# Eighty instead of 64 tokens leave the dense expert products of a PEER layer

**Profile.** How to read it: one execution, slowest core, us unless ns; L and a number is a source line. 1 busy time by engine, 2 the same in 40 slices (tenths; PEclk the granted TensorE clock), 3 DMA queues, 4 the chain that set the end, 5 groups by cost and what they waited for, 6 DMA issues and landing times.

```text
span 1424.1 us, 22569 instructions
## 1 busy us (share of the span) xinstructions
PE 1396.8 (98%) x8225; PEld 1227.4 (86%) x8225; DVE 1204.0 (85%) x2671; ACT 586.9 (41%) x888; POOL 774.1 (54%) x541
## 2 busy tenths in 40 slices
PE   8999999999999999999999999999999999999998
PEld 4888877788899999999999999788888888888886
DVE  5787869767899979999996797888888888898987
ACT  4433144633434434555554443443433333333333
POOL 0230100014569996655657855487876776777760
PEclk9999999999999999999999999999999999999999
DMA  9872333225369998899999979999999999999993
GB/s 376 308 276 90 119 134 102 61 74 165 98 209 330 322 318 283 297 392 388 382 404 387 396 295 359 399 413 416 418 416 369 390 410 402 407 403 406 414 401 152
DMA packets 165061, 440.82 MB, mean 310 GB/s; under 512 B 14832, under 2 KB 63728, under 8 KB 164976
## 3 DMA queue, kind: packets, MB, share of 16 engines
q1 hardware_dynamic: 74048, 195.52, 37.2%
q0 software_dynamic: 51264, 186.67, 34.1%
q10 hardware_dynamic: 39664, 57.58, 10.8%
HBM read 398.40 MB, written 41.29 MB: 309 GB/s over the span
## 4 chain that ended last, share of the span: by engine, by line
PE 74%; DVE 10%; DMA 8%; ACT 3%; POOL 2%; issue 2%; SPq 1%; another core or an unknown queue 0%; ACTq 0%; DVEq 0%; POOLq 0%
PE ps L1979 23%; PE ps L1980 23%; PE ps L1981 23%; DMA blk_raw<-u_t 5%; DVE rows L1730 2%; PE ps L2386 1%; DMA rows<-u_nat,ids 1%; DVE ws_lo L1891 1%; DMA ada_w<-w_ada 1%; ACT ws_hi L1116 1%; PE ps L2325 1%; DMA rows<-u_nat,few_row_ids 1%; POOL rows L788 1%; PE ps L1996 1%; DVE one_plain L1855 0%
## 5 line engine op out<-in xcount | busy, mean ns | idle before, releaser
L1979 PE MATMUL ps<-vs_hi,coef_hi 128*128 128x512 f32 x768 | 299.0, 389 | 2.0 <-DVE coef_lo L1936 2.0
L1980 PE MATMUL ps<-vs_lo,coef_hi 128*128 128x512 f32 x768 | 298.8, 389 | 0.0
L1981 PE MATMUL ps<-vs_hi,coef_lo 128*128 128x512 f32 x768 | 298.8, 389 | 0.0
L1979 PE MATMUL ps<-hT_hi,ws_hi 128*128 128x320 f32 (+1 forms) x832 | 275.0, 331 | 3.6 <-DVE ws_lo L1891 2.3
L1981 PE MATMUL ps<-hT_hi,ws_lo 128*128 128x320 f32 (+1 forms) x832 | 269.9, 324 | 0.0
L1980 PE MATMUL ps<-hT_lo,ws_hi 128*128 128x320 f32 (+1 forms) x832 | 269.9, 324 | 0.0
L1730 DVE CUSTOM_DVE_ANT_0 rows<-rows,ps 128x1024 f32<-128x1024 f32 x192 | 226.4, 1215 | 26.5 <-DMA rows<-u_nat,ids 15.3
L823 POOL TENSOR_TENSOR vs_lo<-blk_raw,vs_hi 128x1024 fp32r<-128x1024 f32 x60 | 144.8, 2413 | 84.1 <-DVE coef_lo L1936 83.8
L788 POOL DMA_INDIRECT rows<-u_nat,ids x128 | 144.4, 1128 | 56.4 <-DVE sp_act L1730 26.7
L1170 ACT ACTIVATE vs_hi<-blk_raw 128x1024 fp32r<-128x1024 f32 x128 | 135.0, 1055 | 92.5 <-PE ps L1981 83.1
L1979 PEld LDWEIGHTS ps<-vs_hi,coef_hi 128*128 128x128 f32 x768 | 144.1, 188 | 32.8 <-DVE coef_lo L1936 2.8
(11 more groups left out here) (359 smaller groups left out, 2695.3 us busy)
## 6 DMA issues: line engine op xcount, KB each, us to landing
blk_raw<-u_t SPq DMA_DIRECT2D x128, 512.0 KB
blk_raw<-v_nat SPq DMA_DIRECT2D x128, 512.0 KB
g_dram<-g_buf ACTq DMA_DIRECT2D x124, 160.0 KB
grp_g<-g_dram ACTq DMA_DIRECT2D x31, 640.0 KB
w_dram<-w_stage SPq DMA_DIRECT2D x32, 512.0 KB
grp_w<-w_dram ACTq DMA_DIRECT2D x31, 512.0 KB
part_w<-w_ada POOLq DMA_DIRECT2D x24, 512.0 KB, 6.0
raw<-w_in SPq DMA_DIRECT2D x20, 512.0 KB, 6.2
```

Source lines behind the costliest of these rows:

```text
L1979: pe.matmul(o, lh, rh, start=start, stop=False, skip_group_check=True)
L1980: pe.matmul(o, lh, rl, start=False, stop=False, skip_group_check=True)
L1981: return pe.matmul(o, ll, rh, start=False, stop=stop, skip_group_check=True)
```

**Timings so far.**

- time, median of 3 runs: 1423.77 us (1423.36 to 1425.74)
- the profiled execution, its span: 1424.1 us
- TensorE busy: 1396.8 us, 98%
- VectorE busy: 1204.0 us, 85%
- GpSimd busy: 774.1 us, 54%
- ScalarE busy: 586.9 us, 41%
- transfers: 440.82 MB, mean 310 GB/s
- chain that ended last: TensorE 74%, VectorE 10%, transfers 8% (of U blocks 5%)
- TensorE's longest waits: spread weights evacuated by ScalarE 3.5 us, picks 2.4 us

**Reference program.**

```python
q = (h @ w_q).reshape(b, n, 8, 256)
s1 = einsum(q[..., :128], keys1); s2 = einsum(q[..., 128:], keys2)   # 128 keys each
v1, i1 = top_k(s1, 16); v2, i2 = top_k(s2, 16)
cand = (v1[..., :, None] + v2[..., None, :]).reshape(b, n, 8, 256)
top_v, top_i = top_k(cand, 16)
ids = take(i1, top_i // 16) * 128 + take(i2, top_i % 16)             # 8*16 = 128 picks a token
w = softmax(top_v)
act = einsum('td,tkd->tk', h, u[ids])
coef = w * gelu(act)                                                 # exact gelu
out = einsum('tk,tkd->td', coef, v[ids])
```

**Modification.** 80 tokens instead of 64 leave the products, which then have 304 columns. The 16 new ones are a second set: their picks are split over eight partition groups of 16 tokens, so they need 16 more gathers; their hidden rows are turned into the same PSUM banks once the first set's rows have been read. The spreading (38 steps of two multiplications a token, 10 of three) starts at block 44 instead of 48 and is laid evenly over 62 blocks. VectorE's lookups of the keys in the search go from f32 halves in PSUM to f16 of full width. Up to block 105 VectorE reads 90 gathered rows from block 44 on, and 21 after it; 65 stay in the V stage. One copy a block of V goes from VectorE to ScalarE, and one row is read ahead of the rests there. The diff, cut to its core:

```diff
 
-FEW = 64
-FEW_G = P // FEW
-FEW_J = PICKS // FEW_G
+FEW_SETS = (64, 16)
+FEW = sum(FEW_SETS)
+FEW_G = tuple(P // tokens for tokens in FEW_SETS)
+FEW_J = tuple(PICKS // groups for groups in FEW_G)
 NU = ND - FEW
 TOK_STEP = 8
 STEPS = ND // TOK_STEP
 FEW_STEP = NU // TOK_STEP
-PART_A = 48
+PART_A = 44
 EXP_AT = PART_A - 5
 REST_DVE = PART_A + 2
-PART_END = PART_A + FEW_STEP // 7 * 8 + FEW_STEP % 7
-FEW_AT = 111
+PART_SPAN = 62
+PART_END = PART_A + PART_SPAN
+FEW_AT = 110
 
 CHUNK = 64
...
 def spreads_after(b):
 
     if FEW_AT <= b < FEW_AT + STEPS - FEW_STEP:
         return FEW_STEP + b - FEW_AT
-    if not PART_A <= b < PART_END or (b - PART_A) % 8 == 7:
+    if not PART_A <= b < PART_END or share(FEW_STEP, b - PART_A, PART_SPAN) == 0:
         return None
-    return (b - PART_A) // 8 * 7 + (b - PART_A) % 8
+    return (b - PART_A + 1) * FEW_STEP // PART_SPAN - 1
 
 
...
-SEARCH_ROWS = ((0,) * 7, (0,) * 7, (2,) * 6 + (1,), (2,) * 6 + (1,))
-SEARCH_AT = ((17, 13), (30, 13))
+SEARCH_ROWS = ((0,) * 7, (0,) * 5 + (2, 2), (2,) * 6 + (1,), (2,) * 6 + (1,))
+SEARCH_AT = ((13, 2), (15, 11), (27, 11))
 EARLY_ROWS = 2
 FIRST_ROWS = sum(map(sum, SEARCH_ROWS)) + EARLY_ROWS
-FEW_FROM = FIRST_ROWS + 6
-U_ROWS = PICKS + FEW_J
-FEW_GELU, FEW_TURN, FEW_COEF = FEW_AT - 4, FEW_AT - 2, FEW_AT - 1
+FEW_GAP = 4
+FEW_FROM = (FIRST_ROWS + 6, FIRST_ROWS + 6 + FEW_J[0] + FEW_GAP)
+FEW_END = FEW_FROM[1] + FEW_J[1]
+U_ROWS = PICKS + sum(FEW_J)
+FEW_GELU, FEW_DIAG, FEW_TURN, FEW_COEF = FEW_AT - 4, FEW_AT - 3, FEW_AT - 2, FEW_AT - 1
 RES_W_AT = EB - 8
...
-    if b < PART_END:
-        return 3 if spreads_after(b) is None else 2
-    if spreads_after(b) is not None:
-        return 2
-    early = sum(act_rows(i) for i in range(PART_A, PART_END)) + STEPS - FEW_STEP
-    places = [i for i in range(PART_END | 1, EB, 2) if spreads_after(i) is None]
-    return share(U_ROWS - V_ACT - FIRST_ROWS - early, places.index(b), len(places))
+    places = [range(PART_A | 1, FEW_GELU, 2), range(FEW_GELU | 1, EB, 2)]
+    counts = [FEW_END - FIRST_ROWS, U_ROWS - V_ACT - FEW_END]
+    late = b >= FEW_GELU
...
-        due = 13 + 6 * k // 5 if k < FIRST_ROWS else max(first[-1], used[k] - 5)
+        due = 12 + 14 * k // 15 if k < FIRST_ROWS else max(first[-1], used[k] - 5)
...
+def turned_again():
+
+    return min(b for b in range(PART_A, EB) if FIRST_ROWS + sum(map(act_rows, range(PART_A, b))) >= FEW_FROM[0] + FEW_J[0])
...
                 else:
                     act.wait_ge(v_mm, b - V_RING + 1)
                 act.activation(vs_hi[b % V_RING][:], blk_raw[b % U_RING][:], ACT.Copy).then_inc(v_hi, 1)
+                if b == 0:
+                    act.wait_ge(w_evac, 2 * STEPS)
+                if b >= 2:
+
+                    act.wait_ge(coef_l, b - 1)
+                e = expert_block(b)
+                act.activation(coef[:, b % 2, NU:ND - CHUNK], w_stage[:, 0, e, NU - SENT_COLS:CHUNK], ACT.Copy)
+                act.activation(coef[:, b % 2, ND - CHUNK:ND], w_stage[:, 1, e, :], ACT.Copy).then_inc(coef_r, 1)
+                act.wait_ge(coef_r, 2 * b + 1)
                 act.wait_ge(coef_done, b + 1)
                 act.activation(coef_hi[:, b % V_RING, :], coef[:, b % 2, :], ACT.Copy).then_inc(coef_r, 1)
+
+            def move_ids(few, g):
+
...
-                step(dve.tensor_copy(cpf[:, 0, :], cp[:]), False)
-                step(dve.tensor_copy(cpf[:, 1, :], cp_at[:, 0, :]), False)
+                step(dve.tensor_copy(cpf, cp[:]), False)
+                step(dve.tensor_copy(place[:, 1, :, :], cp_at[:, 0, :].unsqueeze(2).broadcast_to([P, PICKS, 2])), False)
                 step(dve.tensor_copy(top_of, first[:, :, 0]), False)
                 step(dve.tensor_copy(ids_of, ti[k][:]))
-                step(dve.tensor_copy(tif[:, 1, :, :], ids_of[:, 1, :, :]), False)
-                step(dve.tensor_copy(tif[:, 0, :, 0:1], ids_of[:, 0, :, 0:1]), False)
-                step(dve.tensor_tensor(tif[:, 0, :, 1:TOPK], ids_of[:, 0, :, 1:TOPK], ti[k][:, 0, :, 0:TOPK - 1],
+                step(dve.tensor_copy(place[:, 0, :, :], cpf.unsqueeze(2).broadcast_to([P, PICKS, 2])), False)
+                step(dve.tensor_copy(key_of[:, 1, :, :], ids_of[:, 1, :, :]), False)
+                step(dve.tensor_copy(key_of[:, 0, :, 0:1], ids_of[:, 0, :, 0:1]), False)
+                step(dve.tensor_tensor(key_of[:, 0, :, 1:TOPK], ids_of[:, 0, :, 1:TOPK], ti[k][:, 0, :, 0:TOPK - 1],
                                        ALU.subtract), False)
                 step(dve.tensor_tensor(picks[:, 2, tb, :].rearrange("p (h k) -> p h k", h=PH), first,
                                        top_of.unsqueeze(2).broadcast_to([P, PH, TOPK]), ALU.subtract))
+                step(dve.tensor_scalar(key_words, key_of[:].rearrange("p r h i -> p (r h i)").bitcast(U32), 0, None,
+                                       ALU.bitwise_or))
                 for half in range(2):
-                    for g in range(2):
-                        heads, of = slice(g * PH // 2, (g + 1) * PH // 2), slice(g * PICKS // 2, (g + 1) * PICKS // 2)
-                        by_pick = eq.rearrange("p h k a -> p (h k) a")
-                        shape = [P, PICKS // 2, TOPK]
-                        step(dve.tensor_tensor(by_pick, cpf[:, half, of].unsqueeze(2).broadcast_to(shape),
-                                               (iota_k if half else row_start)[:].unsqueeze(1).broadcast_to(shape),
-                                               ALU.is_equal if half else ALU.is_ge))
-                        step(dve.tensor_tensor(eq, eq, tif[:, half, heads, :].unsqueeze(2).broadcast_to(
-                            [P, PH // 2, TOPK, TOPK]), ALU.mult))
-                        step(dve.tensor_reduce(picks[:, half, tb, of], by_pick, AX, ALU.add))
+
+                    by_two = hit[:].rearrange("p k (i two) -> p k i two", two=2)
+                    shape = [P, PICKS, TOPK // 2, 2]
+                    step(dve.tensor_tensor(by_two, place[:, half, :, :].unsqueeze(2).broadcast_to(shape),
+                                           marks[:, half, :].rearrange("p (i two) -> p i two", two=2).unsqueeze(1).broadcast_to(shape),
+                                           ALU.is_equal if half else ALU.is_ge))
+                    by_head = hit[:].rearrange("p (h k) i -> p h k i", h=PH)
+                    step(dve.tensor_tensor(by_head, by_head, keys_at[:, half, :, :].unsqueeze(2).broadcast_to(
+                        [P, PH, TOPK, TOPK]), ALU.mult))
+                    step(dve.tensor_reduce(picks[:, half, tb, :], hit[:], AX, ALU.add))
                     between()
...
+            def few_masks():
+
+                for i, (tokens, groups) in enumerate(zip(FEW_SETS, FEW_G)):
+                    dve.tensor_reduce(few_mask[i][:], ident[:].rearrange("p (g t) -> p g t", g=groups), AX, ALU.add)
+                    last = dve.tensor_reduce(few_eye[i][:], ident[:].rearrange("p (g t) -> p t g", g=groups), AX, ALU.add)
+                last.then_inc(ptr_taken, 1)
+
+            def few_tokens_again():
+
+                dve.wait_ge(ptr_done, 4)
+                tokens, groups = FEW_SETS[1], FEW_G[1]
+                hi, lo = (t[:, :, NU:NU + tokens].bitcast(F32).unsqueeze(2).broadcast_to([P, KC, groups, tokens])
+                          for t in (hT_hi, hT_lo))
+                dve.tensor_tensor(few_h[:].rearrange("p c (g t) -> p c g t", g=groups), hi, lo, ALU.add).then_inc(ptr_taken, 1)
+
+            def few_diagonals():
+
+                dve.wait_ge(sp_gelu, 1)
+                dve.wait_ge(ptr_taken, 6)
+                for i, (groups, picks_each) in enumerate(zip(FEW_G, FEW_J)):
+                    shape = [P, groups, picks_each]
+                    last = dve.tensor_tensor(few_diag[i][:].rearrange("p (g j) -> p g j", g=groups),
+                                             few_act[:, few_column(i, 0):few_column(i, picks_each)].unsqueeze(1).broadcast_to(shape),
+                                             few_mask[i][:].unsqueeze(2).broadcast_to(shape), ALU.mult)
+                last.then_inc(ptr_taken, 1)
...
-                dve.tensor_copy(coef[:, v % 2, NU:ND], w_stage[:, 1, e, :])
-                dve.tensor_tensor(coef[:, v % 2, SENT_COLS:NU], values[:, SENT_COLS:NU], w_stage[:, 0, e, :], ALU.mult)
+                dve.tensor_tensor(coef[:, v % 2, SENT_COLS:NU], values[:, SENT_COLS:NU], w_stage[:, 0, e, 0:NU - SENT_COLS],
+                                  ALU.mult)
...
             for b in range(EB):
                 coefficients(b)
+                left = act_rows(EB + b - 1) + act_rows(EB + b) if b % 2 else 0
+                some_rows(min(left, 1))
+                ahead = mix_rows(b - 1) + mix_rows(b) if b % 2 and b > MIX_V else 0
+                mix_some(min(ahead, 1))
                 rests(b)
-                if b % 2:
-                    some_rows(act_rows(EB + b - 1) + act_rows(EB + b))
+                some_rows(max(left - 1, 0))
...
                 if b == FEW_TURN:
```

(156 more changed lines are left out.)

**After the run.** The kernel now needs 0.92% more time.

The changed kernel takes 1439.41 us (median of 6 runs, 1436.91 to 1442.83) against 1426.12 us for the kernel before (6 runs): ratio 1.0092, 95% interval 1.0070 to 1.0114. It was forecast to be faster.

A forecast was written before the change was run, and what follows sets the result against it. TensorE was taken to bound the kernel where the change acts. 1423.8 us, less 17 on TensorE, plus 11 of transfer waiting, was given as 1417.5 us, range 1407 to 1427.

The forecast's parts named there:

- TensorE's saving: Product blocks: 304 columns should take 138.8 ns a multiplication, 20.5 us less; after added work TensorE's sum is about 17 us less.
- only 2 us for the early blocks: Search before the spreading: shorter VectorE work roughly meets the 21 us by which TensorE arrives sooner; 2 us allowed.
- The lookups: VectorE's search: 48 operations taking 59 us come to 43 us in 16 bits, 16 us less.
- the transfers: Blocks 44 to 105: 106 MB in about 246 us, 431 GB/s; at 393 it takes 270 us, leaving some 11 us of waiting.
- the cover: Blocks 44 to 105: rows and blocks held ahead, up to 5 MB, cover about 13 us of the transfer time.
- The way to the other side: Blocks 44 to 105: nothing held ahead, full 24 us of transfer and 2 us at the weights, 1432 us; slower had chance 0.20.
- 2 us at the weights: Search: the weights are wanted four blocks earlier, and waiting for them costs 2 us.
- The V stage: Last stage of the kernel: it stays bound by TensorE; no change in time was put on it.

**Why the prediction was wrong.**

**The main cause.** The change shortens TensorE's own work, but two suppliers were already at the pace of the old product blocks, and each was given more to do in a shorter time. GpSimd's gather and rest take 3.53 us for a block that TensorE could now finish in 3.31; relieving it alone (half of each early rest left out) brought the kernel from 1439.4 to 1426.1 us. The transfers wanted by the later blocks are more than the queues bring in TensorE's time, 394 GB/s; halving the loads of U there alone brought it to 1421.2 us. Both together gave 1409.7 us, 29.7 us under the changed kernel and 1.2% under the kernel before.

**TensorE's saving: the mechanism was right, the term too small.** 20.5 us were forecast for 16 columns less, by a line through the spacings at 320 and 512 columns. With GpSimd relieved, a block took 3.31 us instead of 3.52, 0.21 us on each of 128 blocks, 27 us. In the traces the multiplications start 146.7 ns apart at 320 columns, 226.7 at 512 and 137.8 at 304; a line through the first two gives 140.0 at 304, so the line did not hold for this step. The counts by which the spacings had been taken were not at fault: they take in the multiplications across the edges of a stretch (275 counted, 273 begin in it), which shifted both ends of the line by about 1 ns and left its slope.

**Wrong: only 2 us for the early blocks.** The prediction compared VectorE's search with TensorE's arrival and left GpSimd out, although it was busy for 38.22 of 40 us in the kernel before (440 to 480 us). The lookups were in fact shortened by more than forecast, 21 instead of 16 us. But the denser gathers made GpSimd the slowest engine, 3.53 us a block, so these blocks gained nothing (block 33 came 116.4 us after the first, 114.8 before); the rows came late to the search, whose wait for rows rose to 13.2 us; and a gather that waited 8.7 us for VectorE held up the rest behind it, and TensorE with it for 8.8 us. This cost 13.3 us, where 2 were allowed. Halving the loads of U in these blocks instead gave 1437.8 us, so transfers were not the cause there.

The Trainium skill, GPSIMD Engine Reference, section 3.1, puts a two-input elementwise operation on GpSimd, an add of 2048 f32 elements, at 1.96 times VectorE's duration. The trace agrees: the rest of a block, a subtraction of 1024 elements, took 2.41 us there and 1.22 us on VectorE (the median of its 68 rests of V).

**Right in kind, too small: the transfers.** 431 GB/s were asked for and 11 us of waiting forecast, after 13 us of cover by buffers held ahead. Demand and rate came as forecast; the cover was the mis-sized term. From the gelu of block 44 to that of block 106, 62 blocks, the changed kernel shows

```profile
555.30:823.10 267.80, 249.40 (x2126) 243.59 (x2125) 240.91 (x358) 125.04 (x202) 181.34 (x122) 0.99 1.02 394
```

which is 105.5 MB (267.8 x 394), nearly the whole 106 MB of the forecast, in nearly the whole 270 us that it gave for them: some 2 us were covered, not 13. With half of each early rest left out and the loads of U halved from block 44 to 105 the same 62 blocks took 249.7 us, so 18 us were lost here, and halving those loads alone brought the kernel 18.2 us. ScalarE's waits for U rose from 35.0 to 88.0 us. The kernel with sixteen small gathers, 8.3 MB less, took 1428.9 us: the bytes of sixteen of the gathers make up over half of the loss.

The Trainium skill, DMA: Bandwidth & Descriptors, "Issuing engines are not separate DMA queues", says that transfers of all issuing engines run on the same 16 engines and interleave. This agrees: cutting gathers that GpSimd issues shortened ScalarE's wait for blocks that the sync engine loads, from 88.0 to 71.3 us. The same page of the Trainium skill, in "Where 436 GB/s comes from", has a ceiling of 435 GB/s, which the 431 wanted would have nearly filled; the stretch itself moved 394, and the most in any stretch read of the changed kernel's profile was 418, from 1000 to 1050 us.

**The way to the other side came nearest.** As its strongest rival the prediction named 1432 us: nothing held ahead, 24 us of transfer, and 2 us at the weights. For the transfers that is nearly what happened. It left out the early loss of 13 us and had TensorE's saving 7 us too small. The forecast's sum has two slips that change nothing here: 1423.8 - 17 + 11 is 1417.8, not 1417.5, and the 2 us allowed for the early blocks is in none of its terms. The V stage was right: from the last gelu to the end 529.3 us, against 530.3 before; the copy that moved to ScalarE there changed nothing that can be seen.

**What stays open.** With GpSimd relieved, 5.4 us of the stall remained; a later start of the spreading, or a gather placed behind the rest instead of ahead of it, was not tried. With both losses relieved the kernel took 1409.7 us, where 24 us less on TensorE alone would be 1402; the stall is 5.4 of these 8 us, and the others were not taken apart. The 8 us of the late loss that the sixteen gathers do not explain may be the denser packing of the other row reads or buffers that never fill; the runs don't tell them apart.

**What to carry to other kernels.**

When the busiest engine is made faster in a loop, work out the new period first and hold every supplier's work in one period against it, an elementwise helper engine and the transfers included; an engine at 95% of the old period is the next bound. Take the period from the distance between the same event of two blocks, and treat a line through two widths as an estimate for a third: it was 2 ns a multiplication off here, 7 us in all. An in-order engine that both issues gathers and feeds the main engine passes on any wait of a gather: a buffer freed late by one consumer stops another.

**What the runs showed of the hardware that was not expected.**

- Sixteen columns less shortened a multiplication by about 8.9 ns (3.52 us and 3.31 us a block of 24: 146.8 and 137.9 ns), where the line from 320 to 512 columns gave 6.7.
- Products in 16 bits with one operand in PSUM and the result in SBUF took 1.22 us for 2048 elements, as long as 1024 elements in f32 with one operand and the result in PSUM (1.23 us); the reduction of 2048 took 2.29 us in 16 bits, hardly faster per element than in f32 (1.22 us for 1024; 1.12 and 1.20 ns).
- During TensorE's stall of 8.8 us its granted clock fell to 0.50, the lower of its levels (1.2 GHz), from 532.3 to 542.5 us: multiplications then came 0.25 us apart instead of 0.14. On 18 of them, as the chain that ended last shows, this is 18 x 0.11 = 2.0 us on top of the stall. It fell once more, from 692.7 to 696.1 us, at the end of a wait of 2.5 us; the kernel before shows no such fall in these blocks.
- The busy share of the transfers said little about what was left in them: in the blocks from 440 to 480 us the changed kernel showed 0.98 at 341 GB/s, and with half of each early rest left out the same stretch showed 1.03 at 414 GB/s.
